# The depthwise convolution of a third chunk of channels on TensorE

### Which function is being tuned?

```python
def conv_module(h, pw1_w, pw1_b, dw_w, dw_b, ln_g, ln_b, pw2_w, pw2_b):
    D = h.shape[-1]
    a = h @ pw1_w + pw1_b
    u = a[..., :D] * jax.nn.sigmoid(a[..., D:])
    u_pad = jnp.pad(u, ((0, 0), (CONV_WIDTH - 1, 0), (0, 0))) 
    v = lax.conv_general_dilated(
        u_pad, dw_w[:, None, :], window_strides=(1,), padding="VALID",
        dimension_numbers=("NWC", "WIO", "NWC"), feature_group_count=D) + dw_b
    v = jax.nn.silu(layer_norm(v, ln_g, ln_b))
    return v @ pw2_w + pw2_b
```

### Which lines change?

Chunk 5 goes from VectorE's taps to TensorE's diagonal products, which write its result into bank 5. VectorE's five remaining chunks form a group of two and a group of three; the number of rounds between the units is as before.

```diff
--- before.py
+++ after.py
@@ -42,9 +42,9 @@
 EPS = 1e-6
 NB = S // P
 NC = D // P
-PE_CHUNKS = (6, 7)
+PE_CHUNKS = (5, 6, 7)
 DIAGS = 16
-GROUPS = ((0, 1), (2, 3), (4, 5))
+GROUPS = ((0, 1), (2, 3, 4))
 UNIT = 2048
 HALF = UNIT // 2
 RING = 6
@@ -221,6 +221,10 @@
 
             return (pool_b, pool_c)[c // 2 % 2][:, c, PAD:PAD + S]
 
+        def conv_bank(n):
+
+            return ps[:, (6, 7, 5)[n], 0:S]
+
         def gain(name, c):
             return col[:, COL[name] + c:COL[name] + c + 1]
 
@@ -628,7 +632,7 @@
             diagonals(DIAGS, TAPS * len(PE_CHUNKS))
             for n, c in enumerate(PE_CHUNKS):
                 act.wait_ge(s_dused, TAPS * (n + 1))
-                nc.scalar.activation(chan_b[:, c, :], ps[:, 6 + n, 0:S], ACT.Identity, bias=gain("dw_b", c)).then_inc(s_cb, 1)
+                nc.scalar.activation(chan_b[:, c, :], conv_bank(n), ACT.Identity, bias=gain("dw_b", c)).then_inc(s_cb, 1)
             for c in range(NC):
                 act.wait_ge(s_xc, c + 1)
                 nc.scalar.activation(chan_c[:, c, :], chan_b[:, c, :], ACT.Square).then_inc(s_vq, 1)
@@ -1340,7 +1344,7 @@
             for i in range(TAPS * len(PE_CHUNKS)):
                 n, j = i // TAPS, i % TAPS
                 pe.wait_ge(s_diag, i + 1)
-                mm = nc.tensor.matmul(ps[:, 6 + n, 0:S], diags[:, i % DIAGS, :], conv_u[:, PE_CHUNKS[n], j:j + S], start=j == 0,
+                mm = nc.tensor.matmul(conv_bank(n), diags[:, i % DIAGS, :], conv_u[:, PE_CHUNKS[n], j:j + S], start=j == 0,
                                       stop=j == TAPS - 1)
                 mm.then_inc(s_dused, 1)
```

### Where does the old version spend its time?

The page is one execution under the profiler, slowest core; times in us unless marked ns, Lnnn a source line. Parts: engine busy times, 40 slices in busy tenths (PEclk is TensorE's granted clock), DMA queues, the critical chain, the costliest instruction groups (busy, mean ns, idle before and its releaser), DMA issues.

```text
span 1715.2 us, 22429 instructions
## 1 busy us (share of the span) xinstructions
PE 1599.0 (93%) x7768; PEld 1347.0 (79%) x7768; DVE 1320.4 (77%) x1582; ACT 1080.1 (63%) x1398; POOL 31.5 (2%) x60
## 2 busy tenths in 40 slices
PE   7788999997999778699999999999999999999996
PEld 7687788886988577588888788788888888887884
DVE  5655345445699555599998999999999999989996
ACT  5444343444455444477877777777777778777774
POOL 1000000000000000000000000000000000000000
PEclk9898999998999889799999999999999999999998
DMA  9443354552631342597899999999999999999991
GB/s 360 160 160 110 123 194 173 196 194 94 240 125 49 126 143 98 201 368 304 334 370 357 365 348 383 352 364 363 364 363 364 352 361 374 351 376 364 347 377 73
DMA packets 65222, 459.69 MB, mean 268 GB/s; under 512 B 7184, under 2 KB 7312, under 8 KB 11024
## 3 DMA queue, kind: packets, MB, share of 16 engines
q1 hardware_dynamic: 62160, 447.98, 69.0%
q0 software_dynamic: 2736, 9.96, 1.6%
q10 hardware_dynamic: 272, 1.05, 0.1%
HBM read 456.86 MB, written 2.10 MB: 268 GB/s over the span
## 4 chain that ended last, share of the span: by engine, by line
PE 58%; issue 34%; DVE 6%; POOL 1%; ACT 1%; DMA 0%; POOLq 0%; DVEq 0%; ACTq 0%
PE ps L298 53%; DVE buf_b L950 2%; PE ps L1293 1%; DVE w_lo L282 1%; PE ps L1408 1%; PE ps L1205 1%; PE ps L1149 1%; PE ps L1397 0%; POOL stat L389 0%; ACT w_hi L275 0%; POOL row L359 0%; PE ps L1357 0%; DVE buf_c L867 0%; POOL stat L386 0%; DMA buf_c<-x_rows,slot_row 0%
## 5 line engine op out<-in xcount | busy, mean ns | idle before, releaser
L282 DVE TENSOR_TENSOR w_lo<-raw,w_hi 128x1024 fp32r<-128x1024 f32 x838 | 982.3, 1220 | 236.1 <-ACT w_hi L275 235.9
L275 ACT ACTIVATE w_hi<-raw 128x1024 fp32r<-128x1024 f32 x838 | 842.6, 1056 | 371.3 <-PE ps L298 363.6
L298 PE MATMUL ps<-w_hi,xt_hi 128*128 128x512 f32 x1744 | 691.8, 397 | 14.3 <-DVE xt_lo L982 5.9
L298 PE MATMUL ps<-w_lo,xt_hi 128*128 128x512 f32 x1744 | 682.6, 391 | 0.0
L298 PE MATMUL ps<-w_hi,xt_lo 128*128 128x512 f32 x1744 | 681.2, 391 | 0.0
L298 PEld LDWEIGHTS ps<-w_hi,xt_hi 128*128 128x128 f32 x1744 | 330.6, 190 | 84.3 <-issue 13.8
L298 PEld LDWEIGHTS ps<-w_lo,xt_hi 128*128 128x128 f32 x1744 | 330.3, 189 | 70.0
L298 PEld LDWEIGHTS ps<-w_hi,xt_lo 128*128 128x128 f32 x1744 | 331.0, 190 | 65.9
L298 PE MATMUL ps<-xt_hi,w_hi 128*128 128x256 f32 x384 | 111.6, 291 | 6.3 <-DVE xt_lo L736 6.3
L298 PE MATMUL ps<-xt_lo,w_hi 128*128 128x256 f32 x384 | 110.5, 288 | 0.0
L298 PE MATMUL ps<-xt_hi,w_lo 128*128 128x256 f32 x384 | 110.4, 287 | 0.0
(11 more groups left out here) (201 smaller groups left out, 883.5 us busy)
## 6 DMA issues: line engine op xcount, KB each, us to landing
raw<-stream SPq DMA_DIRECT2D x419, 1024.0 KB, 6.4
row<-rows POOLq DMA_DIRECT2D x10, 512.0 KB, 4.7
buf_b<-mem SPq DMA_DIRECT2D x1, 1024.0 KB, 5.0
res<-x SPq DMA_DIRECT2D x1, 1024.0 KB, 17.3
buf_c<-mem SPq DMA_DIRECT2D x1, 1024.0 KB, 4.8
buf_a<-stream SPq DMA_DIRECT2D x1, 1024.0 KB, 6.9
buf_v<-stream SPq DMA_DIRECT2D x1, 1024.0 KB, 9.0
buf_b<-stream SPq DMA_DIRECT2D x1, 1024.0 KB, 5.0
```

The costliest lines, as they stand in the source:

```text
L275: nc.scalar.activation(w_hi[:, r % SPLIT, o], source(u, early)[:, o], ACT.Copy).then_inc(s_hi, 1)
L282: ins = nc.vector.tensor_tensor(w_lo[:, r % SPLIT, o], source(u, early)[:, o], w_hi[:, r % SPLIT, o].bitcast(F32), ALU.subtract)
L298: mm = nc.tensor.matmul(out_ap, lhs, rhs, start=start and i == 0, stop=stop and i == 2)
```

### How fast was the old version?

| | before |
|---|---|
| median of 3 runs | 1716.65 us (1716.5 to 1717.77) |
| the profiled execution's own time | 1717.07 us |
| its span in the trace | 1715.2 us |
| PE busy | 1599.0 us (93%) |
| DVE busy | 1320.4 us (77%) |
| ACT busy | 1080.1 us (63%) |
| L950, DVE taps | 180 instructions, 72.5 us |
| granted TensorE clock, mean | 0.966 |

### What was expected?

It took VectorE and TensorE to end the convolution together, with TensorE binding after the change and one serial chain behind; 9 + 4.5 - 2 + 1 = 12.5 us more gave 1729.0 us, range 1724.0 to 1732.5 us.

### What happened to the run time?

New time over old: 1.0070, so slower.

| | before | after |
|---|---|---|
| median | 1717.21 us (4 runs, 1716.5 to 1718.76) | 1729.45 us (4 runs, 1728.34 to 1730.44) |
| ratio to before, 95% interval | | 1.0070 (1.0052 to 1.0087) |
| the profiled execution's own time | 1717.07 us | 1728.34 us |
| its span in the trace | 1715.2 us | 1726.5 us |
| DVE busy | 1320.4 us | 1308.9 us |

The kernel became 12.2 us slower (1729.45 - 1717.21). VectorE is busy 11.5 us less and TensorE 11.8 us more.

The account below looks back on a forecast made before the run.

Parts of the forecast that it names:

- TensorE ends last and the LayerNorm starts 9 us later for it: Convolution's end: 93 diagonal products end at 567.9 us, channel sums follow, and the LayerNorm starts at about 571.7 us, 9 us late.
- The two terms that the forecast added for the LayerNorm's start: Before the LayerNorm: diagonal products ending at 567.9 us, plus 3.6 us of channel sums behind them.
- 17 rounds of three taps cost 6.8 us and TensorE waits 4.5 us: Last values unit: its low part is ready at 527.3 us, needed at 522.8 us, so diagonal products start 4.5 us later.
- The low clock in the last values unit: Last values unit: the new wait may bring a low clock, for up to 2.5 us; 1 us was added.
- The squares' sums give 2 us back: Squares' sums: they took 5.6 us at a low clock after 5.8 us idle; the shorter gap gives 2 us back.
- One serial chain carries the delay to the end: Everything behind the convolution: one serial chain, so the delay of 12.5 us reaches the kernel's end.
- the expert stage absorbs it: Expert stage: first weights, loaded earlier relative to use, absorb the whole delay, giving 1716.5 us; within 0.2% had chance 0.05.
- a slack of 2.3 us: Last values unit before the change: its low part was ready at 520.5 us and TensorE needed it at 522.8 us.

### Why was the prediction right, with the low clock's share too small?

The measured outcome is 12.2 us more (12.5 were forecast). The main cause: 31 more products of TensorE with diagonal matrices, one for each tap of chunk 5 (0.43 us each, 13.3 us together), stand in the one chain that leads to the LayerNorm; with them left out of the changed kernel it took 1716.26 us, 13.2 us less. Before the change TensorE's channel sums ended at 558.3 us and VectorE's last low parts, behind which the LayerNorm starts, at 562.8 us. So taking taps off VectorE (its busy time fell by 11.5 us) could free these 4.4 us and 1.9 us at the squares' sums, 6.3 us in all, against the 13.3 us that TensorE has more. The second cause is that VectorE's rounds of three taps delay a low part that TensorE needs; with that delay alone taken away the kernel took 1723.28 us, 6.2 us less than after.

Times "into the stretch" count from VectorE's first low part of the memory's chunks, ahead of the keys' products; the stretch ends with the first product of pw2, the second projection of the convolution module.

- TensorE ends last and the LayerNorm starts 9 us later for it. Confirmed. With the rounds between the last three units cut from 6 to 4, the rest as in the change, no wait was left; the LayerNorm then started 92.1 us into the stretch against 83.1 us before, 9.0 us late, and the kernel took 1723.28 us. The low parts of pw2 hid under the products as forecast: VectorE waited 21.1 us behind them. (The two terms that the forecast added for the LayerNorm's start, 567.9 and 3.6 us, give 571.5 and not its 571.7 us; this bears on nothing.)
- 17 rounds of three taps cost 6.8 us and TensorE waits 4.5 us. Confirmed at 4.3 us, in two waits of 0.63 and 3.66 us; the last low part was ready 6.6 us later in the stretch. VectorE's 18 taps between two low parts took 7.2 us where 12 took 4.84 us. With the rounds cut to 4 both waits were gone.
- The low clock in the last values unit: here 1 us was added, where up to 2.5 us were named as possible. This is the term that was too small. The clock fell to 0.50 (1.2 GHz) at the end of the 3.66 us wait and stayed there for seven products in 2.9 us; together with the 4.3 us the diagonal products started 6.3 us late (54.6 us into the stretch against 48.2), so the low clock and the restart cost 2.0 us. With chunk 5's products left out, and the rounds as in the change, the same wait was followed by twelve products at the low clock, 1.1 us more; there the start came at 54.8 us only because the part ahead was 0.8 us shorter. With the rounds cut to 4, with or without these products, it came at 48.3 and 48.2 us. So the low clock's price is 2 us in the kernel after, and it differs by about 1 us between these two traces. The Trainium skill, page "TensorE: Matmul & The Clock Gate", section "What's actually happening", states that an array that has idled runs at 1.2 GHz and gets back to 2.4 GHz through sustained activity; the trace agrees, with 0.50 behind the 3.66 us of idling.
- The squares' sums give 2 us back. Confirmed at 1.9 us: they took 3.72 us at a granted clock of 1.00 behind 1.42 us of idling, where before it was 5.59 us, with a mean clock of 0.65, behind 5.82 us.
- One serial chain carries the delay to the end, against the possibility that the expert stage absorbs it. Confirmed: from the first product of pw2 to the end of the span 1139.5 us before and 1139.4 us after. That these agree to 0.1 us is partly chance, as this part took from 1136.3 to 1139.5 us in the six traces. But the medians show the same: the 31 products cost 13.2 and 12.7 us of the whole time (with the delayed low part and without it), and 13.1 and 13.4 us of the stretch.

By the trace, then, the sum is 9.0 + 4.3 + 2.0 - 1.9 = 13.4 us for the stretch, which is what the stretch shows (109.41 - 95.98). The forecast of 12.5 us lay nearer to the medians' 12.2 us, but the total does not tell the two apart: the interval of the ratio is 8.9 to 14.9 us, what lies ahead of the stretch was 2.0 us shorter in the profiled execution of after, and between executions of one kernel up to 5 us were seen. So the close agreement in total is partly chance; the mechanism rests on the stretch.

That no relief of VectorE could have paid much shows in a run with no delayed low part and with chunk 5's convolution left out altogether: 1710.58 us, 6.6 us under before. That is the most that a chunk off VectorE was worth with TensorE as it stood, and moving the chunk to TensorE costs 13 us against it. The Trainium skill, page "Perfetto Trace Analysis", section "Optimization Strategy", says to find, within the regime of interest, what blocks the engine one optimizes. Here the busy shares of the span (PE 93%, DVE 77%) did not show that both engines bind this stretch; its timeline did, with TensorE's last diagonal product at 554.5 us and VectorE's last tap at 556 us.

### What carries over to other kernels?

Where two engines share a job and finish close together, moving a piece from one to the other gains nothing that the receiver has not got room for: compare the two ends in the timeline of that stretch, and add the moved piece at the receiver's own price (0.43 us a tap here against 0.40). Work that is interleaved in rounds must be counted in instructions, not rounds: a round of three taps in place of two delayed a weight part by 6.8 us, and a slack of 2.3 us covered only a third. A new wait on TensorE can cost more than itself: here 4.3 us of waits made the next work start 6.3 us late, as the clock fell behind the longer one.

### What did the runs show of the hardware?

- A float32 product of 128 x 128 by 128 x 256 has a cadence of 0.43 us at the full clock, in all six traces, with VectorE busy beside it or not. The Trainium skill, page "FP8 and Floating Point Precision", section "TensorE Precision Notes", names four passes through the array for true FP32. The trace is in line with several passes: a product of the same shape in fp32r has a cadence of 0.12 us.
- VectorE's tap on 256 elements has a cadence of 0.40 us in groups of two and in groups of three (23.86 us for 60, 16.71 us for 42), so a wider group hid no latency here.
- TensorE came back at 1.2 GHz behind each wait of 3.7 us: behind the new one, and in all six traces behind the one at the stretch's begin (3.67 or 3.68 us), where products of 256 columns in fp32r then had a cadence of 0.21 instead of 0.12 us. Behind 1.4 us it did not: the squares' sums then took 3.72 us in each of the five traces with that wait, at a granted clock of 1.00 in the kernel after.
- How long the clock stays low behind the same wait differs: 7 products in one trace and 12 in another behind the new wait, 25 or 16 behind the one at the stretch's begin. Each of these differences is worth about 1 us.
- Executions of one kernel lay up to 5.3 us apart (1720.44 to 1725.73 us). A stretch between two instructions of the trace resolves more: there the 31 products cost 13.1 and 13.4 us, and the delayed low part 6.3 and 6.6 us, each measured in two pairs of kernels. That they agree to 0.3 us is partly luck, with about 1 us of the clock's scatter in each trace.
